# Moving the S5 chunk sums ahead of attention, the chunk scan onto GpSimd, and modulation sums beside other work, in a hybrid encoder layer on eight cores

**Profile.** One profiled execution on the slowest core, in us unless ns is written; L12 is line 12 of the kernel. 1 busy time (PEld: TensorE's weight loads), 2 busy tenths in 40 slices (PEclk: granted clock), 3 DMA queues, 4 the chain that ended last, 5 costly groups with the idle time before them and its releaser, 6 DMA issues.

```text
span 2828.8 us, 39421 instructions; the slowest of 8 cores (2815.6 to 2828.8 us)
## 1 busy us (share of the span) xinstructions
...
## 2 busy tenths in 40 slices
...
GB/s 168 157 275 286 281 186 156 141 123 126 128 190 147 183 127 145 114 153 231 109 0 1 102 198 186 154 92 194 89 187 97 172 133 136 149 120 156 68 157 30
DMA packets 241464, 413.21 MB, mean 146 GB/s; under 512 B 104496, under 2 KB 148560, under 8 KB 231408
## 3 DMA queue, kind: packets, MB, share of 16 engines
...
## 4 chain that ended last, share of the span: by engine, by line
PE 65%; DVE 11%; DMA 7%; issue 7%; ACT 3%; SPq 3%; ACTq 1%; POOL 1%; DVEq 1%; POOLq 0%
PE ps_h L1704 21%; PE ps_h L1727 11%; PE pj_ps L687 10%; PE ps_acc L1018 4%; PE ps_fr L1684 4%; PE ps_s L1001 3%; PE pj_ps L684 3%; DMA g_s<-ysb 2%; PE gr_ps L645 2%; DVE xn L797 2%; ACT pT L1036 2%; PE ps_b L263 1%; PE ss_ps L655 1%; DMA Us<-uo 1%; DMA v_s<-vo 1%
## 5 line engine op out<-in xcount | busy, mean ns | idle before, releaser
L1704 PE MATMUL ps_h<-h2T,w 128*128 128x512 bf16 x2816 | 621.9, 380 | 5.2 <-ACT h2T L1805 4.7
L1627 POOL TENSOR_TENSOR sacc<-sacc,sqr 128x512 f32<-128x512 f32 x160 | 202.6, 1266 | 793.6 <-ACT sqr L1746 785.1
L1704 PEld LDWEIGHTS ps_h<-h2T,w 128*128 128x128 bf16 x2816 | 275.7, 98 | 349.2 <-issue 23.6
L687 PE MATMUL pj_ps<-xn,win_b 128*128 128x512 bf16 x1664 | 391.6, 388 | 6.8 <-ACT uo L735 4.1
L1924 DVE TENSOR_TENSOR actT<-ps_h,silu 128x512 bf16<-128x512 f32 x176 | 121.5, 691 | 399.2 <-PE ps_h L1704 258.4
L1727 PE MATMUL ps_h<-actT,w_b 128*128 128x512 bf16 x1408 | 305.2, 379 | 0.0
L1036 ACT ACTIVATE pT<-ps_s 128x1024 bf16<-128x1024 f32 x192 | 197.1, 1027 | 193.9 <-PE ps_s L1001 189.8
L1061 DVE TENSOR_TENSOR pTm<-pT,maskT 128x1024 bf16<-128x1024 bf16 x192 | 168.5, 886 | 196.8 <-ACT pT L1036 195.6
L1018 PE MATMUL ps_acc<-pTm,vd 128*65 128x128 bf16 (+1 forms) x1280 | 189.3, 318 | 93.8 <-DVE acc L1069 36.6
L687 PEld LDWEIGHTS pj_ps<-xn,win_b 128*128 128x128 bf16 x1664 | 164.7, 100 | 220.8 <-issue 47.8
L797 DVE TENSOR_TENSOR xn<-xb,rsb 128x2048 bf16<-128x2048 bf16 x72 | 219.3, 3087 | 56.3 <-PE pj_ps L687 52.6
...
## 6 DMA issues: line engine op xcount, KB each, us to landing
...
```

Source lines behind the costliest of these rows:

```text
L687: i = e.matmul(out=pj_ps[n % 4][:], lhsT=win_b[:, kc, col0:col0 + 128], rhs=xn[b][:, kc, :], start=(kc == 0), stop=(kc == 7))
L1627: e.tensor_tensor(out=sacc[i % 2][:], in0=sacc[i % 2][:], in1=sqr[g % 2][:], op=ALU.add).then_inc(s_add, 1)
L1704: i = e.matmul(out=h_bank(tt, 2 * j + wi)[:], lhsT=w13[k % NW][:, wi, kc, :], rhs=h2T[:, kc, :], start=(kc == 0), stop=(kc == 7))
```

**Timings so far.**

| what | us |
|---|---|
| median of 3 runs (lowest, highest) | 2830.16 (2829.02, 2838.29) |
| the profiled execution, its span | 2830.38, 2828.8 |
| spans of the 8 cores | 2815.6 to 2828.8 |
| stage 0 | 0 to 138.7 |
| stage A, oth tiles; first own tile's first product taken up by DVE | 138.7 to 469.0 |
| stage A, own and halo tiles | 469.0 to 811.4 |
| stage B | 811.4 to 1236.3 |
| stage C1 | 1236.3 to 1372.9 |
| C2 | 1372.9 to 1537.2 |
| C3 | 1537.2 to 1640.2 |
| stage E up to the first FFN matmul | 1640.2 to 1743.8 |
| the rest of E | 1743.8 to 2828.8 |

**Reference program.**

```python
mod = silu(c) @ w_ada + b_ada            # 6 x 1024: sh1, sc1, g1, sh2, sc2, g2
h   = rmsnorm(x, norm1_g) * (1 + sc1) + sh1
q, k, v, u = split(h @ w_in, 4)          # 512 columns each
attn = dilated_attention(rope(q), rope(k), v)   # windows (128,1), (512,4), (2048,16)
ssm  = s5_bidirectional(u, ...)          # y = forward + backward scan + d_skip*u; gelu; GLU
x   = x + g1 * (concat(rmsnorm(attn), rmsnorm(ssm)) @ w_o)
h   = rmsnorm(x, norm2_g) * (1 + sc2) + sh2
x   = x + g2 * ((silu(h @ w1) * (h @ w3)) @ w2)
y   = rmsnorm(x, final_g)
```

**Modification.** Six parts, in the order of the program:

1. Stage 0: the small loads go from SP's queue to ACT's, the b and c loads from ACT's to POOL's; the ring has six buffers instead of four; the bias matmuls over eight w_in pieces become sums on DVE (`acc2`, `dve_0_acc2`) and one round of TensorE at the end.
2. Oth tiles: no `xn`; TensorE multiplies `xb` itself, DVE multiplies the product by `rsb` out of PSUM (`utm`), ACT adds the bias (`uo`). Four `xb` buffers instead of three.
3. Own tiles: the `w_ada` sums stand here. ACT multiplies a 128x1024 piece by `silu_c` (`act_a_mod`, four a tile), POOL adds it to `accw` (`pool_a_mod`), and stores each finished quarter in memory (`accd`).
4. C1 ahead of attention. `VDT`, `Ys`, `dent` and others are not loaded at its front any more; `acc1` is loaded from `accd`, and the 64 mod matmuls stand at C1's end. `G` goes into `Gx`, in which the scan then works in place.
5. Attention with POOL's casts first and then the scan (`pool_c2`), same four ops a step. SP loads `Ys`, `Xt` and `VDT` ahead of the last head pair's stores.
6. C3 starts with `dent`, `U_own` and the copies of `Hs`; SP also loads `w_o`, E's first `atr`, `rdt` and five pairs of w13 between the stores of `ysb`, ACT scales `wo` between the groups, POOL loads `xq[0]` and `wglu`. E starts with the loads of `gt`; `xq[1]` and `w2` are issued at once.

The diff, cut to its core:

```diff
@@ stage 0
-            for kc in range(8):
-                n = 8 + kc
-                e.wait_ge(s_wr[n % 4], 16 * (n // 4 + 1))
...
-                e.matmul(out=ps_vb[:], lhsT=shb[:, kc, :], rhs=wring[n % 4][:, 1024:1536], start=(kc == 0),
-                         stop=(kc == 7)).then_inc(s_wb, 1)
+            e.wait_ge(s_ac2, 8)
+            for j in range(12):
+                col0 = j * 128 if j < 8 else 512 + j * 128
+                i = e.matmul(out=ps_b[:, j:j + 1], lhsT=acc2[:, col0:col0 + 128], rhs=ones_f[:, 0:1],
+                             start=(j == 0), stop=(j == 11), skip_group_check=True)
+            i.then_inc(s_wb, 1)
+            e.matmul(out=ps_vb[:], lhsT=ones_f[:], rhs=acc2[:, 1024:1536], start=True, stop=True).then_inc(s_wb, 1)
...
+        def dve_0_acc2(e, kc):
+            n = 8 + kc
+            e.wait_ge(s_wr[n % 6], 16 * (n // 6 + 1))
...
+                e.scalar_tensor_tensor(out=acc2[:], in0=wring[n % 6][:], scalar=modc[:, kc:kc + 1], in1=acc2[:],
+                                       op0=ALU.mult, op1=ALU.add).then_inc(s_ac2, 1)
@@ stage A, oth tiles (act_a_tile, dve_a_tile)
-                    e.activation(out=uo[ti % 2][:, cc, :], in_=pj_ps[(n + cc) % 4][:], func=AF.Identity,
+                    e.activation(out=uo[ti % 2][:, cc, :], in_=utm[cc % 2][:], func=AF.Identity,
                                  bias=qkub[:, 8 + cc:9 + cc]).then_inc(s_ua, 1)
...
-            dve_a_xn(e, ti + 1)
+            if ti + 1 >= NOTH:
+                dve_a_xn(e, ti + 1)
...
+                    e.tensor_tensor(out=utm[cc % 2][:], in0=pj_ps[(n + cc) % 4][:], in1=rsb[ti % 2][:], op=ALU.mult).then_inc(s_uv, 1)
@@ stage A, own tiles
+        def pool_a_mod(e, n):
+            cb, kc = divmod(n, 8)
+            e.wait_ge(s_am, n + 1)
+            if kc:
...
+                e.tensor_tensor(out=accw[:], in0=accw[:], in1=wst[n % 2][:], op=ALU.add).then_inc(s_pa, 1)
+                e.wait_ge(s_pa, 7 * cb + kc)
+            if n + 2 < 32:
+                pool_a_wld(e, n + 2)
+            if kc == 7:
+                e.dma_start(out=accd.ap()[cb], in_=accw[:]).then_inc(s_acd, 16)
@@ stage B
             e.dma_start(out=maskT[:], in_=consts.ap()[:, 640:1152]).then_inc(s_mask, 16)
-            pool_b_mod(e)
             n = 0
             for wsrc, wdst in ((w1, w1b), (w3, w3b)):
...
+            pool_c2(e)
@@ the scan: c_dv becomes c_po, Hall and G2 become Gx
+                h_in = bass.AP(Gx, st * 64, [[129 * 64, 128], [32, 2], [dd, 2], [1, 16]])
+                h_sw = bass.AP(Gx, st * 64 + 32, [[129 * 64, 128], [-32, 2], [dd, 2], [1, 16]])
+                h_out = bass.AP(Gx, (st + 1) * 64, [[129 * 64, 128], [32, 2], [dd - 128, 2], [1, 16]])
                 own()
+                c_po.up(e.tensor_tensor(out=v4(hp_[b2][:]), in0=h_in, in1=v4(A32[:, 0, :, :]), op=ALU.mult))
+                c_po.up(e.tensor_tensor(out=v4(hq_[b2][:]), in0=h_sw, in1=v4(A32[:, 1, :, :]), op=ALU.mult))
                 own()
+                c_po.up(e.tensor_tensor(out=hp_[b2][:], in0=hp_[b2][:], in1=hq_[b2][:], op=ALU.add))
                 own()
+                c_po.up(e.tensor_tensor(out=h_out, in0=v4(hp_[b2][:]), in1=h_out, op=ALU.add))
@@ C3 (sp_c3)
+            e.wait_ge(s_hs, 8)
+            for n in range(4):
+                e.dma_start(out=wos[n], in_=w_o.ap()[n * 128:(n + 1) * 128, :]).then_inc(s_wos, 16)
+            e.wait_ge(s_den, 32)
+            sp_e_at(e, 0)
             for g in range(32):
+                if 8 <= g < 12:
+                    e.wait_ge(s_wo, g - 7)
+                    e.dma_start(out=wos[g - 8], in_=w_o.ap()[(g - 4) * 128:(g - 3) * 128, :]).then_inc(s_wos, 16)
+                if 20 <= g < 20 + NW:
+                    sp_e_w13(e, g - 20)
                 e.wait_ge(s_ysb, g + 1)
@@ the programs' order of stages (each engine)
+            sp_c1(e)
+            stage_end(e, "sync")
             sp_b(e)
             stage_end(e, "sync")
-            sp_c1(e)
-            stage_end(e, "sync")
```

More of the change, by code:

```diff
@@ L105, in build @@
     W_s = dint("W_s", [128, 3, 32, 128], F32)
+    accd = dint("accd", [4, 128, 1024], F32)
     g_s = dint("g_s", [4, 8, 128, 512], F32)
@@ L144, in build @@
         s_wffn = sem("s_wffn")
-        s_wr = [sem(f"s_wr{i}") for i in range(4)]
+        s_wr = [sem(f"s_wr{i}") for i in range(6)]
+        s_ac2 = sem("s_ac2")
         s_xt = [sem(f"s_xt{i}") for i in range(2)]
@@ L443, in build @@
         s_us = sem("s_us")
+        s_wal = [sem(f"s_wal{i}") for i in range(2)]
+        s_am = sem("s_am")
+        s_pa = sem("s_pa")
+        s_acd = sem("s_acd")
         N_TAB = 128
@@ L448, in build @@
             if is_oth[ti]:
-                bank_free += [((s_ua, s_uv)[cc % 2], 2 * ti + cc // 2 + 1) for cc in range(4)]
+                bank_free += [(s_uv, 4 * ti + cc + 1) for cc in range(4)]
                 continue
@@ L461, in build @@
             uo = [sb(f"uo{i}", [128, 4, 512], BF16, pa1) for i in range(2)]
+            utm = [sb(f"utm{i}", [128, 512], F32, pa1) for i in range(2)]
             with ExitStack() as pw:
@@ L485, in build @@
             ud = sb("ud", [128, 4, 8, 512], BF16, pa2)
+            wst = [sb(f"wst{i}", [128, 1024], F32, pa2) for i in range(2)]
+            accw = sb("accw", [128, 1024], F32, pa2)
         pa.close()
@@ L1021, in pe_b @@
                         i.then_inc(s_pvA if h == 0 else s_pvB, 1)
-            e.wait_ge(c_ad.sem, 4 + 28 * 2)
-            e.wait_ge(s_ex, len(seq))
-            for j in range(32):
-                i = e.matmul(out=s_ps[0][:, 0, j:j + 1], lhsT=acc1[:, j * 128:(j + 1) * 128], rhs=ones_f[:, 0:1],
-                             start=(j == 0), stop=(j == 31), skip_group_check=True)
-            i.then_inc(s_ppar, 1)
         def act_b(e):
@@ L1168, in sp_c1 @@
+        psc.close()
+        def sp_c1(e):
+            for comp in range(2):
+                for c2 in range(2):
+                    for j2 in range(2):
+                        a_ = ((0, 1), (3, 0))[comp][c2]
+                        e.dma_start(out=VD[64 * comp:64 * comp + 64, c2, j2, :, :].rearrange("p q k -> p (q k)"),
+                                    in_=P8_s.ap()[64 * j2:64 * j2 + 64, a_ * 288:(a_ + 1) * 288]).then_inc(s_vd, 16)
             for comp in range(2):
@@ L1230, in pe_c1 @@
                     i.then_inc(s_g, 1)
+            e.wait_ge(s_ld1, 64)
+            for j in range(32):
+                i = e.matmul(out=mod_ps[:, j:j + 1], lhsT=acc1[:, j * 128:(j + 1) * 128], rhs=ones_f[:, 0:1],
+                             start=(j == 0), stop=(j == 31), skip_group_check=True)
+            i.then_inc(s_ppar, 1)
         def act_c1(e):
@@ L1319, in hs_out @@
+            own()
         def hs_out(comp, j2, dr):
```

465 lines of the change are left out of this document (230 added, 235 removed).

**Estimate beforehand.** Each stage was taken to have its own limit, with scan, E's front, half of stage 0 and part of A bound by latency; -39 - 52 + 22 + 0 + 37 - 137 - 31 = -200 from 2830.4 gave 2630, range 2550 to 2725.

**After the run.** The edit saved 4.3% of the run time.

| | before | after |
|---|---|---|
| median us (lowest, highest) | 2833.84 of 4 runs (2829.02, 2838.29) | 2715.7 of 4 runs (2700.66, 2927.57) |
| ratio of the times | | 0.9566, 95% interval [0.9518, 0.9613] |
| the profiled execution, its span (slowest core) | 2830.38, 2828.8 (core 7) | 2718.89, 2717.3 (core 6) |
| spans of the cores | 2815.6 to 2828.8 | 2646.9 to 2717.3 |

The forecast was 2630, the range 2550 to 2725.

A forecast was written before the change was run, and what follows sets the result against it.

The forecast's parts named there:

- Stage 0: Stage 0: small loads land at 14 us, DVE goes on at 18, -16; 33 us behind `modc`, -23; sum -39 us.
- Oth tiles: First tiles of stage A: without `xn`, POOL's table products and DVE no longer lock each other out; -52 us.
- Own tiles: Core's own tiles: POOL's additions hold up DVE's `qko`, 2.8 us a tile; the w_ada loads cost nothing; +22 us.
- C1: Chunk sums, now ahead of attention: loads that leave -14, `accd` load +4, mod matmuls +10; 0 us.
- Attention and scan: Attention's stage: scan starts at 200 us behind the casts, steps 2.2 us beside attention, 1.6 after; ends at 462, +37 us.
- C3: Scan's old place and C3: 267.3 us become C3 alone, 130 us, first `ysb` at 33; -137 us.
- E's front: Start of stage E: `tanh` follows `sn`, 5 us more for the w2 load; 103.6 us become 72, -31 us.
- the forecast's own case: Whole kernel: the terms as forecast, 2630 us, likeliest span 2580 to 2675; chance 0.52.
- rival 2: Scan in attention's stage: POOL's step takes twice DVE's, 2.3 us alone, 3.1 beside attention; 2723 us, chance 0.13.
- rivals 1, 3 and 4: Scan: 1, hidden, 2580 us, chance 0.24; 3, strided ops 0.9 us and more, 2876, 0.04; 4, starts after attention, 2801, 0.04.

The follow-up runs named there:

- the second of the stage 0 runs: Changed kernel with the small loads first on SP's queue and POOL issuing b and c only once these have landed; 2697 us.
- three buffers: Changed kernel with three buffers instead of two for the w_ada pieces beside the own tiles; no total given, own tiles' period 34.6 to 35.0 us.
- short mask multiply: Changed kernel with DVE's mask multiply `pTm` in attention cut from 512 columns to 16; no total given, the scan takes 220 to 223 us.
- casts between the steps: Changed kernel with the scan started at once in attention's stage and one weight cast issued behind every second scan step; 2648 us.

**Why the prediction was right, and where it was wrong.**

The direction was right and the size was not: 4.3% less time, where the forecast had 7.1%. Four of its seven terms came within 7 us; three missed, by 19 to 28 us and all towards too much gain.

- **Stage 0 (-39, measured -20).** The step that failed is "I take their landing at 14 us": the small loads were taken off a queue, and it was not asked what is issued beside them from other queues. The six pieces of w_ada and POOL's b and c were, and the small loads landed at 34. With both behind them, `th` came at 13 (the second of the stage 0 runs). Even then the stage ended at 101 to 113 and not at the forecast's 100: "From there to `modc` (82.40) DVE is the chain and moves with it" holds only until DVE runs out of pieces of w_ada. The rest of the term, 33 us behind `modc`, measured 31.7 to the stage's end.
- **Oth tiles (-52, -42 to -46).** The mechanism fits, the size a little high; no run tried it by itself. The table products no longer meet `xn`: POOL is busy 191 us beside these tiles instead of 263. The two Gram sums that the earlier trace rows and the forecast call those of tiles 15 and 23 are the 18th and the 26th; between them it takes 11.0 us a tile now instead of 17.07. What binds now, on the chain of work followed back from the window's end, is for 44% of it the landing of the stores of `uo`, for which ACT waits 36.0 us in all, and 10.6 more ahead of its first own product; the DMA engines are busy 0.86 of the window at 285 GB/s.
- **Own tiles (+22, +46 to +50).** The forecast had one cost, the additions' hold on `qko`, 2.8 us a tile; measured 2.6 (three buffers less the kernel before), and by the mechanism that it named. It named the loads of w_ada as nothing, "two ahead". That step failed: ACT takes them in order between the `qraw`, so behind a late piece the `qraw` is late, and TensorE stands at the product that needs it; 1 to 3.5 us a tile.
- **C1 (0, +1).** The total was right; its parts (-14, +4, +10) were not taken apart.
- **Attention and scan (+37, +44).** The mechanism was right and the size near: start at 204 (200), a step of 2.26 beside attention (2.2) and 1.66 alone (1.6), 38 steps left over (31). The short mask multiply shows the cause of the 2.26, the casts between the steps that the start behind the casts is what leaves 64 us over.
- **C3 (-137, -132).** Right within 5 us, with the first `ysb` 37.5 us after the start on the slowest core (33; 31.2 to 37.5).
- **E's front (-31, -7).** The same step failed as in stage 0: "5 more for the w2 load, issued at once". The old wait for `wo` had kept `xq[1]` and w2 out of `gt`'s way; without it `gt` takes 45.6 us instead of 19. With `gt` first the front is 56 to 59, better than the forecast's 72.

The time lies outside the 2580 to 2675 of the forecast's own case. It is inside the range only by the part that was added for rival 2, whose 2723 it comes near, but not by its mechanism: POOL's small op took 0.32 us, the 1.66 of a step is no doubling of DVE's 1.16, and rivals 1, 3 and 4 did not come either. That the range held is luck: the loss came from three waits for loads, which no rival named. A total that fits a rival proves nothing before its stages have been looked at.
